# Pairing TensorE's filler work and moving the query transposes in the attention of a hybrid diffusion step

## The chip, the cores and the metric

The kernel runs on one core of a Trainium2 chip. The metric is the device time of one execution in microseconds (us). The core has five engines that run side by side and meet at semaphores: TensorE (PE, matrix products and transposes through the array), VectorE (DVE), ScalarE (ACT), GpSimd (POOL) and SyncE (SP, which issues the weight loads). Matrix products land in eight PSUM banks.

## The reference, cut to what matters

Two groups of tokens, 128 context and 512 latent tokens, go through two layers with shared weights. In each layer a projection gives the inputs of three groups of heads, and two of them are attention by softmax: six query heads with two key heads in a window (group B), and four heads with a two-dimensional neighbourhood and a learned bias (group C). The attention, cut to its core:

```python
s = jnp.concatenate([s_ctx, s_loc, snk], -1)      # keys of the context, of the window, and a sink (B)
p = jax.nn.softmax(s, -1)
o = p[..., :lc] @ v_ctx + p[..., lc:] @ v_window
x = layer_norm(alpha * x + gate_a * (concat(A, B, C) @ w_out))
h = x * (1 + scale_f) + shift_f                   # then the experts
```

The shifts, scales and gates come from a modulation, `silu(c) @ w_ada[l] + b_ada[l]`: a product of two vectors (the two groups' conditions) with a 1024 x 6144 matrix per layer. It depends on no token, so it can be computed at any time before its rows are used.

## The kernel before, in words

Tokens stand in five tiles of 128 (`NT` = 5; tile 0 is the context). The attention of a layer is a list `U` of 25 pairs of heads: 15 of group B (tile 0 to 4, three pairs each), then 10 of group C (two on the context, eight on the grid). One loop, `for i in range(len(U) + 3)`, runs over them on TensorE, and the same loop stands on VectorE and ScalarE with the work that answers it. In iteration i TensorE does, in the order of the program:

- `scores(i)`, L1246 to L1271: the scores of pair i, into two banks. VectorE then adds the bias (group C, L2284), takes the maxima (L2286), ScalarE takes the exponentials (L1836), and one iteration later VectorE divides by the sums (L2310).
- `queries(t + 1)`, L1205, behind the second pair of heads of tiles 0 to 3: the queries of the next tile, turned for its scores; ScalarE copies them out (`evac_queries`, L1805).
- in iterations 7 to 12 the keys and queries of group C (L1215, L1223).
- `turned(i - 2)`, L1281: the weights of pair i - 2, turned, which wait for L2310; ScalarE copies them out (L1851).
- `values(i - 3)`, L1307: their products with the values, which wait for that copy.
- `fill(...)`, L840: one unit of the modulation, 256 of its columns, 8 products in the program (16 instructions in the trace). `fill1` is the second part of this layer's modulation, 16 units in iterations 0 to 15; `fill2` is the first part of the next layer's, 8 units in iterations 17 to 24, in the first layer only.

So the words "unit", "pair of units" and "iteration" below mean L840 work and the turns of this loop. These products use the array in different shapes: scores 64 rows by 128 columns, queries and values 128 by 64, units 128 by 32, the other turns 128 by 128.

Iteration 16 (`MOD_READ`) holds `ada_cols`, which hands the finished modulation to VectorE. VectorE builds the router's weights from it (L2000), and in iteration 18 TensorE sums them (`router_sums`, L1338). GpSimd loads and masks the biases of group C in the same stretch (L2890).

The order of the engines is written out by hand: each engine works off its own list, and waits on semaphores. PSUM banks 0 to 6 are handed out in turn to the jobs in the order in which TensorE opens them. The weights of the units lie in a ring: SyncE issues the next load into a slot when TensorE has used the unit that held it (L724). The first two of the four units of `w_out` (the output projection behind the attention, L1384) take the slots of the seventh and eighth unit of `fill2` in the first layer, and SyncE's list is strictly in order, so that all four wait for these. When the last pair's values are done GpSimd loads the rows of the modulation, broadcast to all partitions (L2782), multiplies them (L2941 to L2944), and then takes the root that VectorE waits for (L2928, then L2355) before it adds the next tile's residual (L2371, L2373) and TensorE turns that tile for the router (L1397).

Of the kernel before, what the change touches and what calls it, by code (L numbers as in the profile page):

```python
# [24 lines left out]
SEQ, NLAT, DEPTH, PAST = 128, 512, 2, 128  # L25
# [22 lines left out]
ADA0 = 2 * D // UN  # L48
# [360 lines left out]
def program(nc, A, table):  # L409
    ev = Events(table)  # L410
    with ExitStack() as ctx:
# [407 lines left out]
        def _(eng):  # L819
# [145 lines left out]
            for l in range(DEPTH):  # L965
# [233 lines left out]
                def queries(t):  # L1199
                    bk = jobs.open("BQ", l, t)  # L1200
                    eng.wait_ge(*jobs.room())
                    for h in range(HB // 2):
                        for s in range(2):
                            at = C_QB + (h + HB // 2 * s) * HD
                            last = eng.matmul(bk[half_rows(s), h * P:(h + 1) * P], zv[:, t, at:at + HD], ident, start=True, stop=True)  # L1205
                    last.then_inc(*jobs.filled())
# [77 lines left out]
                def values(i):  # L1284
                    kind, t, h = U[i]
                    bk = jobs.open("O", l, i)
                    eng.wait_ge(*jobs.room())
                    for s in range(2):
                        eng.wait_ge(*jobs.empty("T", l, i, s))
                    vs = []  # L1290
                    for s in range(2):
                        if kind == "B":
                            vc = slice(C_VB + s * HD, C_VB + (s + 1) * HD)
                            lo, nl = b_keys(t) if t else (0, 0)
                            vs.append([zv[:, 0, vc]] if t == 0 else
                                      [b["bv"][:, s * HD:(s + 1) * HD]] + [zv[:, 1 + lo + k, vc] for k in range(nl)])
                        else:
                            hc = slice((2 * h + s) * HD, (2 * h + s + 1) * HD)
                            vs.append([zv[:, 0, C_VC:C_VC + D_C][:, hc]] if t == 0 else
                                      [c["cv"][:, hc]] + [c["vp"][:, t - 1, k, hc] for k in range(2)])  # L1300
                    if kind == "C":
                        eng.wait_ge(*ev.at("vp", l))
                    nk = n_keys(U[i])
                    for j in range(nk):
                        for half in range(2):
                            s = of_half(U[i], half)
                            last = eng.matmul(bk[half_rows(half), 0:P], vs[s][j], c["pT"][:, i % 2, s, j * P:(j + 1) * P],  # L1307
                                              start=(j == 0), stop=(j == nk - 1))
                    last.then_inc(*jobs.filled())
# [33 lines left out]
                for i in range(len(U) + 3):  # L1343
                    if i == ROUTER_SUMS:
                        router_sums()
                    if i < len(U):
                        kind, t, h = U[i]
                        scores(i)
                        if kind == "B" and h == 1 and t + 1 < NT:
                            queries(t + 1)  # L1350
                    if C_PROLOGUE <= i < C_PROLOGUE + 6:
                        if i % 2 == 0:
                            grid_keys((i - C_PROLOGUE) // 2)
                        else:
                            grid_queries((i - C_PROLOGUE) // 2)
                    if 0 <= i - 2 < len(U):
                        turned(i - 2)
                    if i >= 3:
                        values(i - 3)
                    if i == MOD_READ + 1:  # L1360
                        gates_turned()
                    if i == MIX_A:
                        mixer_a()
                    if i < MOD_READ:
                        fill(fill1, 1)
                    if i == MOD_READ:
                        ada_cols()
                    if i > MOD_READ:
                        fill(fill2, 1)
                if l + 1 < DEPTH:  # L1370
                    ada_cols()
                for i in range(len(U)):
# [206 lines left out]
        def _(eng):  # L1579
# [73 lines left out]
            for l in range(DEPTH):  # L1653
# [171 lines left out]
                for i in range(len(U) + 4):  # L1825
                    if i >= 4 and i % 2 == 0:
                        evac_o(i - 4)
                    if i < len(U):
                        kind, t, h = U[i]
                        nk = n_keys(U[i]) * P  # L1830
                        for s in range(2):
                            u = 2 * i + s
                            bk = jobs.bank("S", l, i, s)
                            eng.wait_ge(*jobs.full("S", l, i, s))
                            eng.wait_ge(*ev.at("negmax", l, i))
                            eng.activation(c["p"][:, i % 3, s, 0:nk], bk[:, 0:nk], ACT.Exp,  # L1836
                                           bias=sm[:, 0, u:u + 1], accum_out=sm[:, 1, u:u + 1]).then_inc(*jobs.freed("S", l, i, s))
                        if kind == "B":
                            eng.wait_ge(*ev.at("sinkarg", l, i))
                            eng.activation(sm[:, 2, 2 * i:2 * i + 2], sm[:, 2, 2 * i:2 * i + 2], ACT.Exp).then_inc(*act.event("esink", l, i))  # L1840
                            if h == 1 and t + 1 < NT:
                                evac_queries(t + 1)
                    if C_PROLOGUE <= i < C_PROLOGUE + 6 and i % 2 == 0:
                        evac_grid_keys((i - C_PROLOGUE) // 2)
                    if 0 <= i - 2 < len(U):
                        v = i - 2
                        nk = n_keys(U[v]) * P
                        for s in range(2):
                            bk = jobs.bank("T", l, v, s)
                            eng.wait_ge(*jobs.full("T", l, v, s))  # L1850
                            eng.activation(c["pT"][:, v % 2, s, 0:nk], bk[:, 0:nk], ACT.Copy).then_inc(*jobs.freed("T", l, v, s))  # L1851
                    if i < NT:
                        centred_squares(i)
                    if i == MOD_READ + 1:
                        gates_turned()
                    if i == MIX_A:
                        for k in (0, 2):
                            bk = jobs.bank("X", l, k)
                            eng.wait_ge(*jobs.full("X", l, k))
                            eng.activation(hTv[:, k, P:NTOK], bk[:, :], ACT.Copy).then_inc(*jobs.freed("X", l, k))  # L1860
                    if i == MOD_READ - 1:
                        ada_copy(l, ADA0)
                    if i == MOD_READ + ADA0 and l + 1 < DEPTH:
                        ada_copy(l + 1, 0)

                def choose_exps(part):
# [1232 lines left out]
```

## Time and profile before

| | us |
|---|---|
| median of 3 runs | 1566.78 (1566.05 to 1568.35) |
| span of the profiled execution | 1567.7 |
| TensorE busy in the span | 1420.1 (91%) |
| VectorE, ScalarE, GpSimd busy | 612.1, 335.2, 366.3 |
| attention of the first layer | about 284 to 397 on the span's clock |
| attention of the second layer | about 1035 to 1146 |

The span of the profiled execution lies 0.9 us above the median of the runs, within what the runs spread. Start times below are us from the span's start. In a timeline the first number is the start, the second the length of the row; instructions of one form that follow each other stand in one row with their count, and the brackets give the idle time of the engine before it and what ended that.

### The profile page before, as it was taken

Reading aid. Unit: us, or ns where it says so; the run is one execution under the profiler, and the core shown is the slowest. Engines: PE = TensorE matmul, PEld = TensorE weight load, DVE = VectorE, ACT = ScalarE, POOL = GpSimd, SP = SyncE. Lnnn points to the kernel's source line nnn. Section 1 sums busy time; section 2 is a strip of 40 time slices with the busy share of each in tenths; the row PEclk is TensorE's granted clock in tenths of the full one; section 3 lists DMA queues with packets and bytes.
Section 4 is the critical chain, followed back from the end, with each engine's and each line's share of the span. In section 5 each row is a group of like instructions: output and inputs, shape, how many; then the busy total and the mean of one; then the engine's idle time right before and its main releaser. Section 6 shows DMA issues by size and latency. Waiting matters only on the chain.

```text
span 1567.7 us, 25250 instructions
## 1 busy us (share of the span) xinstructions
PE 1420.1 (91%) x9681; PEld 1087.0 (69%) x9681; DVE 612.1 (39%) x1449; ACT 335.2 (21%) x853; POOL 366.3 (23%) x471
## 2 busy tenths in 40 slices
PE   6999999898998999995899999989798889999764
PEld 5889889665887666553588989866577766656441
DVE  1121333678278212120442133357838841212116
ACT  2211111564111111110141111146411111111002
POOL 0000025532451211111010000654256222121101
PEclk9999999999998999998999999999999999999987
DMA  9311111774818999999542011167260699999944
GB/s 382 120 65 57 45 60 39 267 290 155 320 41 316 374 414 419 419 418 377 216 128 68 33 64 51 49 208 282 89 257 39 230 370 381 419 418 419 415 183 171
DMA packets 76741, 355.37 MB, mean 227 GB/s; under 512 B 20464, under 2 KB 23792, under 8 KB 43088
## 3 DMA queue, kind: packets, MB, share of 16 engines
q1 hardware_dynamic: 43056, 292.66, 47.4%
q0 software_dynamic: 20416, 46.73, 8.2%
q10 hardware_dynamic: 13152, 14.37, 2.8%
q8 instruction: 79, 1.29, 0.3%
q14 instruction: 38, 0.31, 0.1%
HBM read 341.25 MB, written 32.07 MB: 238 GB/s over the span
## 4 chain that ended last, share of the span: by engine, by line
PE 70%; DVE 7%; DMA 7%; SPq 6%; issue 4%; POOL 3%; ACT 1%; ACTq 0%; DVEq 0%; POOLq 0%
PE bank L1148 21%; PE bank L1514 12%; PE bank L1535 6%; SPq L742 5%; PE bank L1384 4%; DMA ring<-in_w_exp 4%; PE bank L937 2%; PE bank L1132 2%; PE bank L840 2%; PE bank L1307 2%; DMA att<-mod_rows 2%; PE bank L1281 1%; PE bank L1494 1%; PE bank L1094 1%; PE bank L872 1%
## 5 line engine op out<-in xcount | busy, mean ns | idle before, releaser
L1148 PE MATMUL bank<-ring,hT 128*128 128x256 f32 (+1 forms) x1600 | 339.2, 372 | 1.1 <-DVE z L2224 1.1
L1148 PEld LDWEIGHTS bank<-ring,hT 128*128 128x128 f32 x1600 | 291.7, 191 | 37.6 <-issue 1.6
L1514 PE MATMUL bank<-z,att 128*64 128x256 f32 (+2 forms) x960 | 180.8, 397 | 13.9 <-DMA ring<-in_w_exp 10.0
L1514 PEld LDWEIGHTS bank<-z,att 128*64 128x64 f32 (+2 forms) x960 | 119.7, 152 | 52.0 <-issue 12.6
L1384 PE MATMUL bank<-ring,hT 128*128 128x256 f32 x640 | 143.0, 382 | 1.7 <-ACT hT L1821 1.1
L1384 PEld LDWEIGHTS bank<-ring,hT 128*128 128x128 f32 x640 | 121.1, 192 | 17.9 <-issue 2.0
L2671 DVE TENSOR_TENSOR att<-att,bank 128x256 f32<-128x256 f32 x36 | 15.2, 421 | 286.9 <-ACT att L1909 286.9
L3006 POOL DMA_INDIRECT expert_rows<-att,cur x36 | 37.1, 1031 | 374.7 <-DVE att L2684 365.5
L1514 PE MATMUL bank<-ring,att 128*64 128x256 f32 (+2 forms) x672 | 114.9, 405 | 4.4 <-issue 4.4
L1514 PEld LDWEIGHTS bank<-ring,att 128*64 128x64 f32 (+2 forms) x672 | 70.3, 144 | 22.2 <-issue 6.8
L1535 PE MATMUL bank<-ring,att 128*64 128x512 f32 (+2 forms) x240 | 74.2, 610 | 8.3 <-DVE att L2690 5.0
L2224 DVE COPY z<-bank 128x512 f32<-128x512 f32 (+3 forms) x35 | 20.2, 578 | 152.5 <-PE bank L1148 152.5
L1669 ACT ACTIVATE z<-bank 128x512 f32<-128x512 f32 (+2 forms) x37 | 19.0, 516 | 264.4 <-PE bank L1148 247.6
L1909 ACT ACTIVATE att<-bank 128x256 f32<-128x256 f32 x36 | 13.8, 383 | 283.9 <-PE bank L1514 283.9
L1836 ACT ACTIVATE att<-bank,sm 128x384 f32<-128x384 f32 (+2 forms) x100 | 55.4, 559 | 85.3 <-DVE sm L2289 44.9
L2684 DVE COPY att<-bank 128x512 f32<-128x512 f32 x36 | 24.9, 692 | 113.0 <-PE bank L1535 113.0
L1514 PE MATMUL bank<-hT,att 128*64 128x256 f32 (+2 forms) x240 | 51.0, 396 | 18.2 <-DMA z<-in_w_exp 14.8
L2286 DVE TENSOR_REDUCE sm<-bank 128x1 f32<-128x384 f32 (+2 forms) x100 | 50.4, 532 | 27.9 <-PE bank L1253 14.9
L2829 POOL TENSOR_TENSOR att<-z,const 128x64 f32<-128x64 f32 x64 | 23.7, 400 | 140.2 <-ACT z L1669 139.1
L1514 PEld LDWEIGHTS bank<-hT,att 128*64 128x64 f32 (+2 forms) x240 | 32.8, 153 | 32.3 <-DMA z<-in_w_exp 16.5
L1535 PEld LDWEIGHTS bank<-ring,att 128*64 128x64 f32 (+2 forms) x240 | 22.6, 142 | 45.8 <-issue 39.0
L2993 POOL DMA_INDIRECT att<-h_rows,att x36 | 38.4, 1066 | 60.3 <-PE bank L1494 23.6
(405 smaller groups left out, 2375.6 us busy)
## 6 DMA issues: line engine op xcount, KB each, us to landing
z<-in_w_exp SPq DMA_DIRECT2D x74, 1024.0 KB, 18.5
ring<-in_w_exp SPq DMA_DIRECT2D x72, 1024.0 KB, 20.4
ring<-in_w_ada SPq DMA_DIRECT2D x41, 1024.0 KB, 5.7
ring<-in_w_in SPq DMA_DIRECT2D x24, 1024.0 KB, 5.0
hT<-in_w_exp SPq DMA_DIRECT2D x24, 1024.0 KB, 24.4
att<-in_w_exp SPq DMA_DIRECT2D x12, 1024.0 KB, 7.7
ring<-in_w_out SPq DMA_DIRECT2D x8, 1024.0 KB, 9.0
z<-expert_rows ACTq DMA_DIRECT2D x16, 512.0 KB, 8.7
```

The costliest lines, as they stand in the source:

```text
L742: eng.dma_start(wslot[n], src(q)).then_inc(landed, 16)
L840: last = eng.matmul(ada_ps[32 * j:32 * j + 32, P:P + UN], cond_at(m, 2 * j + kk), w[:, 2 * j + kk, :], start=(m == 0 and kk == 0), stop=(m ...
L937: last = eng.matmul(bk[:, i * UN:(i + 1) * UN], hTv[:, k, t * P:(t + 1) * P], w[:, k, :], start=(i == 0 and k == 0), stop=(k == KD - 1), s ...
L1132: last = eng.matmul(bk[:, i * UN:(i + 1) * UN], hTv[:, k, t * P:(t + 1) * P], ws[n][:, k, :], start=(k == 0), stop=(k == KD - 1))
L1148: last = eng.matmul(bk[:, i * UN:i * UN + nw], hTv[:, k, t * P:(t + 1) * P], w[:, k, 0:nw], start=(k == 0), stop=(k == KD - 1))
L1384: last = eng.matmul(bk[:, i * UN:(i + 1) * UN], hTv[:, k, t * P:(t + 1) * P], w[2 * half + i][:, k, :], start=(k == 0), stop=(k == KD - 1))
L1514: last = eng.matmul(bank[2 + j][c * m_:(c + 1) * m_, u * DE:(u + 1) * DE], rows, wv[c][k // 4][:, k % 4, :], start=(k == 0), stop=(k == KD ...
L1535: last = eng.matmul(bank[5 + half][c * m_:(c + 1) * m_, :], e["hmT"][:, j, k * P + c * m_:k * P + (c + 1) * m_], wv[c][k][:, half * 512:(h ...
L1836: eng.activation(c["p"][:, i % 3, s, 0:nk], bk[:, 0:nk], ACT.Exp, bias=sm[:, 0, u:u + 1], accum_out=sm[:, 1, u:u + 1]).then_inc(*jobs.free ...
L2286: eng.tensor_reduce(sm[:, 0, 2 * i + s:2 * i + s + 1], bk[:, 0:nk], AX, ALU.max).then_inc(*dve.step())
L2993: eng.indirect_dma_start(e["xg"][:, j, :], None, h2_dram[l], bass.IndirectOffsetOnAxis(ap=col, axis=0), bounds_check=last_row(b_, NTOK), o ...
L3006: eng.indirect_dma_start(y_dram[l], bass.IndirectOffsetOnAxis(ap=cur[:, 2 + j:3 + j], axis=0), e["ob"][:, j, :], None, bounds_check=last_r ...
```

## The change

Three things move, in both layers' loops. The turned queries of the next tile no longer stand between scores and turned weights, but behind the values' products; ScalarE's copy of them moves behind its copies of the turned weights. The units stand two at a time behind every second pair of heads: in iterations 1, 3, ..., 15 for `fill1`, and 18, 20, 22, 24 for `fill2`. ScalarE's copy of the next layer's first modulation moves by one iteration, from 24 to 25. No instruction is added or removed.

```diff
                     if i < len(U):
                         kind, t, h = U[i]
                         scores(i)
-                        if kind == "B" and h == 1 and t + 1 < NT:
-                            queries(t + 1)
...
                     if i >= 3:
                         values(i - 3)
+                    if i < len(U) and kind == "B" and h == 1 and t + 1 < NT:
+                        queries(t + 1)
...
-                    if i < MOD_READ:
-                        fill(fill1, 1)
+                    if i < MOD_READ and i % 2 == 1:
+                        fill(fill1, 2)
                     if i == MOD_READ:
                         ada_cols()
-                    if i > MOD_READ:
-                        fill(fill2, 1)
+                    if i > MOD_READ and i % 2 == 0:
+                        fill(fill2, 2)
...
-                            if h == 1 and t + 1 < NT:
-                                evac_queries(t + 1)
...
+                    if i < len(U) and kind == "B" and h == 1 and t + 1 < NT:
+                        evac_queries(t + 1)
...
-                    if i == MOD_READ + ADA0 and l + 1 < DEPTH:
+                    if i == MOD_READ + ADA0 + 1 and l + 1 < DEPTH:
                         ada_copy(l + 1, 0)
```

On TensorE in the first layer, iteration 7 (L1246 to L1253 scores, L1205 queries, L1223 keys of group C, L1281 turned weights, L1307 values, L840 a unit):

```order
 L1246 MATMUL bank<-z 128x128 x2
 L1248 MATMUL bank<-z 128x384 x2
 L1253 MATMUL bank<-maskb,identb 128x128 x4
+L1223 MATMUL bank<-const,z 128x128 x4
+L1281 MATMUL bank<-const,att 128x128 x6
+L1307 MATMUL bank<-att,z 64x128 x6
 L1205 MATMUL bank<-const,z 64x128 x6
-L1223 MATMUL bank<-const,z 128x128 x4
-L1281 MATMUL bank<-const,att 128x128 x6
-L1307 MATMUL bank<-att,z 64x128 x6
-L840 MATMUL bank<-ring,cond 32x256 x8
+L840 MATMUL bank<-ring,cond 32x256 x16
```

The queries now stand behind the values, in the same shape of the array, and the unit behind them has become two.

On TensorE in the first layer, the last iterations of the loop, from the scores of iteration 23 (L1268, L1271) on, before:

```order
L1268 MATMUL bank<-z,att 128x128 x2
L1271 MATMUL bank<-z,att 128x256 x2
L1281 MATMUL bank<-const,att 128x128 x6
L1307 MATMUL bank<-att,z 64x128 x2
L1307 MATMUL bank<-att 64x128 x4
L840 MATMUL bank<-ring,cond 32x256 x8
L1268 MATMUL bank<-z,att 128x128 x2
L1271 MATMUL bank<-z,att 128x256 x2
L1281 MATMUL bank<-const,att 128x128 x6
L1307 MATMUL bank<-att,z 64x128 x2
L1307 MATMUL bank<-att 64x128 x4
L840 MATMUL bank<-ring,cond 32x256 x8
```

and after:

```order
L1268 MATMUL bank<-z,att 128x128 x2
L1271 MATMUL bank<-z,att 128x256 x2
L1281 MATMUL bank<-const,att 128x128 x6
L1307 MATMUL bank<-att,z 64x128 x2
L1307 MATMUL bank<-att 64x128 x4
L1268 MATMUL bank<-z,att 128x128 x2
L1271 MATMUL bank<-z,att 128x256 x2
L1281 MATMUL bank<-const,att 128x128 x6
L1307 MATMUL bank<-att,z 64x128 x2
L1307 MATMUL bank<-att 64x128 x4
L840 MATMUL bank<-ring,cond 32x256 x16
```

The seventh unit of `fill2` has moved from iteration 23 to iteration 24, next to the eighth.

## Rows read from the trace of the kernel before

**Rows 1.** Stretches: busy us of each engine (instructions), granted clock, DMA share, GB/s.

```profile
284.00:397.00 113.00, 101.71 (x1156) 66.50 (x1156) 86.28 (x265) 62.98 (x216) 43.90 (x62) 0.97 0.69 250
1107.00:1115.00 8.00, 4.65 (x33) 3.70 (x30) 7.68 (x21) 1.09 (x3) 2.73 (x3) 0.82 0.01 2
1131.00:1139.00 8.00, 6.51 (x66) 4.65 (x68) 7.52 (x21) 5.40 (x18) 0.00 (x0) 1.00 0.01 2
```

**Rows 2.** Timeline of PE, the prologue: two units of the modulation together.

```profile
28.75 1.94 PE L904 MATMUL bank<-z,cond 128*32 128x256 f32 x32
30.61 4.58 PE L937 MATMUL bank<-ring,hT 128*128 128x256 f32 x20
```

**Rows 3.** Timeline of PE, first layer, iteration 22 and the next scores.

```profile
379.75 0.49 PE L1268 MATMUL bank<-z,att 64*128 64x128 f32 x4
...
382.33 1.07 PE L840 MATMUL bank<-ring,cond 128*32 128x256 f32 x16
383.33 0.49 PE L1268 MATMUL bank<-z,att 64*128 64x128 f32 x4
```

**Rows 4.** Timeline of PE, first layer, iteration 7: the queries and what follows.

```profile
312.59 0.88 PE L1205 MATMUL bank<-const,z 128*64 128x128 f32 x12
313.40 0.66 PE L1223 MATMUL bank<-const,z 128*128 128x128 f32 x4
```

**Rows 5.** Timeline of PE, second layer, iteration 22: no unit in it.

```profile
1129.53 0.49 PE L1268 MATMUL bank<-z,att 64*128 64x128 f32 x4
...
1131.00 0.92 PE L1281 MATMUL bank<-const,att 128*128 128x128 f32 x6 [0.55 <-DVE att L2310]
1132.33 0.44 PE L1307 MATMUL bank<-att,z 128*64 128x128 f32 x4 [0.41 <-ACT att L1851]
...
1133.14 0.49 PE L1268 MATMUL bank<-z,att 64*128 64x128 f32 x4
```

**Rows 6.** Timeline of DVE, second layer: the start of iteration 21.

```profile
1127.83 0.43 DVE L2284 TENSOR_TENSOR bank<-bank,z 128x256 f32<-128x256 f32 x1 [0.39 <-PE bank L1271]
```

**Rows 7.** Waits of the first layer's attention: us in total, times, longest.

```profile
PE bank L1281 <- DVE att L2310: 1.8, 3, 0.9
...
PE bank L1307 <- ACT att L1851: 0.9, 2, 0.5
```

**Rows 8.** Timeline of DVE, first layer, iteration 14: maxima, then the division.

```profile
347.22 1.02 DVE L2286 TENSOR_REDUCE sm<-bank 128x1 f32<-128x384 f32 x2 [1.46 <-PE bank L1253]
...
348.98 0.75 DVE L2310 TENSOR_SCALAR att<-att,sm 128x384 f32<-128x384 f32 x2
```

**Rows 9.** Timeline of PE: the router's sums in both layers.

```profile
361.00 2.23 PE L1338 MATMUL bank<-att,const 128*128 128x144 f32 x16 [1.13 <-DVE hT L2269]
...
1112.42 3.73 PE L1338 MATMUL bank<-att,const 128*128 128x144 f32 x16 [2.13 <-DVE hT L2269]
```

**Rows 10.** Timeline of POOL, first layer: bias masks, loads of rows, first product.

```profile
353.37 2.48 POOL L2890 TENSOR_TENSOR att<-att,const 128x512 f32<-128x512 f32 x2 [11.51 <-DMA z<-bias_full]
...
396.17 1.08 POOL L2782 DMA_DIRECT2D z<-mod_rows  x2 [20.59 <-PE bank L1307]
...
413.39 2.35 POOL L2941 TENSOR_TENSOR att<-att,z 128x1024 f32<-128x1024 f32 x1 [13.02 <-DMA att<-mod_rows]
```

**Rows 11.** Timeline of SP, first layer: the loads of w_out.

```profile
387.15 0.33 SPq L724 DMA_DIRECT2D ring<-in_w_out  x1
...
390.72 1.80 SPq L724 DMA_DIRECT2D ring<-in_w_out  x3
```

**Rows 12.** A stretch of the first layer behind the attention: columns as in rows 1.

```profile
396.00:398.00 2.00, 1.42 (x9) 1.25 (x9) 0.80 (x5) 0.18 (x1) 1.83 (x4) 1.00 0.99 418
```

**Rows 13.** Timeline of DVE, first layer: the wait for GpSimd's root.

```profile
428.20 0.21 DVE L2355 TENSOR_SCALAR lnv<-lnv 128x1 f32<-128x1 f32 x1 [12.10 <-POOL lnv L2928]
```

**Rows 14.** Timeline of PE, first layer: start of the output projection, later turn.

```profile
396.99 17.50 PE L1384 MATMUL bank<-ring,hT 128*128 128x256 f32 x80 [0.58 <-issue]
...
431.92 1.06 PE L1397 MATMUL bank<-const,x 128*128 128x128 f32 x8 [0.95 <-DVE x L2373]
```

## The prediction

> **What bounds the kernel now.** I read the stretches first, then TensorE's timeline through both attentions, then VectorE's, GpSimd's and SyncE's at the places where TensorE waits, then the waits. In the first layer's attention TensorE is busy 101.71 of 113 us at a granted clock of 0.97, VectorE 86.28, ScalarE 62.98 [rows 1]: TensorE sets the pace, with VectorE not far behind. So it matters how much of the moved work is TensorE's own time, and how much of it is cover for VectorE and ScalarE. The second layer shows the loop without cover: it has no `fill2`, and its iteration 22 takes 3.61 us, of which 0.55 is a wait for VectorE's division and 0.41 one for ScalarE's copy [rows 5]; the first layer's iteration 22, with a unit in it, takes 383.33 - 379.75 = 3.58 us [rows 3]. A unit of 1.0 us there costs almost nothing, since it fills waits.
>
> **The change, part by part.** The clock below is the span's, i is the turn of the loop.
>
> *Two units together.* One unit between values and scores takes 383.33 - 382.33 = 1.00 us from start to start [rows 3]. Two together in the prologue take 30.61 - 28.75 = 1.86 [rows 2]. A pair of units saves 0.14, and there are 8 + 4 in the first layer and 8 in the second: 20 x 0.14 = 2.8 us of TensorE's time.
>
> *Queries beside values.* Alone they take 313.40 - 312.59 = 0.81 [rows 4]. Beside values they need no change of the array's shape; I price that as the pair's 0.14. It holds for tiles 2, 3 and 4 of each layer (tile 1's queries stand in iteration 1, which has no values): 6 x 0.14 = 0.8 us. With the pairs that is 3.6 us, the most the change can give, if all of it lay on the path.
>
> *The cover in iterations 0 to 17, both layers.* The pair makes the odd iterations long and the even ones bare. In a bare iteration the next turned weights still wait for VectorE: from the maxima of iteration 14 to the end of its division it is 348.98 + 0.75 - 347.22 = 2.51 us [rows 8]. A bare iteration of this loop is some 2.65 us (worked out below), and the short scores of group C make the step from 14 to 15 less than that, so that a wait of some 0.3 to 0.5 appears in iteration 15, and another for ScalarE's copy behind it. Against it stand 8 x 0.14 + 3 x 0.14 = 1.5 us per layer. But this stretch doesn't end on TensorE: the router's sums wait 1.13 us in the first layer and 2.13 in the second for VectorE [rows 9], and VectorE runs there beside GpSimd's bias masks, which begin when their loads land, after a wait of 11.51 us [rows 10]. Time won or lost on TensorE up to there goes into this wait. GpSimd's loads are issued after VectorE's last normalization in iteration 11, which comes somewhat earlier, since iteration 10 is now bare. Bounds per layer: -1.5 (everything comes through) to +1.0 (the waits in 13 and 15 exceed the wait that hides them). I take -0.35 for each layer, -0.7 together, nearer to nothing since the wait behind stands in both layers. The unit that leaves iteration 17 of the first layer uncovers the router's sums (2.13 instead of 1.13, as in the second layer), and comes back in iteration 18, where a wait for VectorE covers it.
>
> *The cover in iterations 19 to 27 of the first layer.* Bare iterations 19, 21, 23; pairs in 20, 22, 24. From VectorE's start in iteration 21 at 1127.83 it is 3.17 us to the turned weights of iteration 22 at 1131.00 and 4.50 to its values at 1132.33 [rows 5, 6]. A bare iteration without waits is 3.61 - 0.55 - 0.41 = 2.65. So each iteration behind a bare one loses about that 0.96 again, and the one in 20, where GpSimd's last masks slow VectorE, I put at 1.6: together 2 x 1.1 + 1.6 = 3.8, a little over 0.96 since VectorE also starts late behind a pair. Off go the three pairs' 0.42 and the waits that stand there today, 0.9 for the copies and, of the 1.8 for the divisions, one of the two that share what the longest leaves, 0.45 [rows 7], and some 0.5 in gaps too short for that list: 3.8 - 0.42 - 1.35 - 0.5 = 1.5 us more. Bounds: -0.4 (only the pairs count) to +2.4.
>
> *The loads of `w_out`.* SyncE issues the first unit at 387.15, when the seventh unit of `fill2` (iteration 23) is done, and three at 390.72, when the eighth is [rows 11]. GpSimd's loads of the modulation's rows start at 396.17, behind the last values [rows 10]: 9.0 and 5.45 us later. With both units at the end of iteration 24 the same turned weights and values of iterations 25 to 27 follow, but without the two waits that stand in them today, some 0.45 each [rows 7]: 5.45 - 0.9 = 4.5 us. The three loads lie 4.5 us ahead, the first 0.93 more (half of the 1.86), 5.5. The DMA engines run full there, share 0.99 at 418 GB/s [rows 12]. A unit is 1024 x 256 float32, 1.05 MB. Today 4.19 - 1.05 - 5.45 x 0.418 = 0.9 MB are left when GpSimd starts; then 4.19 - 5.5 x 0.418 = 1.9 MB, or 2.1 if the first load alone doesn't fill the engines in its 0.93 us: 1.0 to 1.2 MB or 2.4 to 2.9 us more in front of the rows that land at 413.39 [rows 10]. Behind these stand GpSimd's six products, the root that VectorE waits 12.10 us for [rows 13], the residual, and TensorE's turn at 431.92, which already waits 0.95 us for it [rows 14]. There is no slack in this chain, so what the rows land later the projection waits longer. Bounds 0 (the rows bound by something else) to 2.9; I take 2.4. TensorE then waits some 3.3 us in one piece. In the second layer a wait of 2.13 us was followed by products at the low level (granted clock 0.82 over the stretch [rows 1]): 16 took 3.73 instead of 2.23 us [rows 9]. Price 0 to 1.5, I take 1.0. The projection itself does not wait for the weights: the first unit has 396.99 - 387.15 = 9.8 us today [rows 11, 14] and 6.3 then, and 1.05 MB at 418 GB/s is 2.5 us. In the second layer `w_out` lies in slots free long before, and nothing of this happens.
>
> *ScalarE's moves.* Copying the queries behind the turned weights lets the values start earlier in four iterations, and delays scores two iterations on by nothing, since a whole iteration lies between. The copy of the modulation in iteration 25 is followed by `ada_cols` only behind iteration 27. Both at nothing; if they weren't hidden, 0.5 each.
>
> **Sum.** -0.7 + 1.5 + 2.4 + 1.0 = +4.2 us against the profiled execution's span of 1567.7, that is 1571.9. The span lies 0.9 above the runs' median of 1566.78; against that, 1571.0.
>
> **The rivals.** *The loads do not bite* (same). If the rows' landing keeps its 413.39 - 396.99 = 16.4 us behind the projection's start, the last two terms go: -0.7 + 1.5 = +0.8, 1567.6. For it: the first layer's projection waits only 0.95 us today, so a late issue may be made up by two requests running at once. Against it: share 0.99.
>
> *The waits give way to the saved time* (faster). At the loop's bare iterations, if VectorE and ScalarE catch up during each pair, all 3.6 us come through and no wait is added: 1563.2. For it: ScalarE and VectorE are idle 50 and 27 us of 113 [rows 1]. Against it: the waits of rows 5 stand in the second layer with VectorE doing nothing else. It decides once iterations 19 to 27 of the first layer end no later than 396.99.
>
> *The clock falls in the bare iterations* (much slower). With waits of 0.4 to 1 us every second iteration, TensorE could run at its low level: eight iterations of 3.58 us [rows 3] are 28.6, some 27 of them busy; at 3.73/2.23 that is 18 us more, and if half of it falls 9, 1580. The stretch 1131 to 1139, with waits of 0.4 to 0.55 in each iteration, shows a granted clock of 1.00 [rows 1, 5], so I give it little. The Trainium skill speaks for it: "TensorE: Matmul & The Clock Gate", section "A second HAM failure mode: psum-queue depth-cycling", has a kernel whose short idles between groups of products, as it goes round PSUM banks, made the clock fall and rise all the time; by it this change, which concentrates the idles, would lose on both layers. The trace of the second layer's last iterations does not agree with it.
>
> **How the numbers follow.** Forecast (slower, 1569.9 to 1573) 0.52; loads do not bite 0.34; faster 0.10; clock 0.04. A difference under 0.2%, 3.1 us, can't be told from none in this kernel. Slower takes the forecast and the clock, less the forecast's lower edge: 0.54; same 0.36; faster 0.10. The range reaches from inside the faster case, 1565, to the forecast with its bounds at their upper ends (+1.0 for each layer's first part, +2.4, +2.9 and +1.5 = +8.8, never all at once), of which I take 1574.5.
>
> **What would show it.** In the profile after: L840 in groups of 32 of about 1.93 us; waits of TensorE before L1281 and L1307 in iterations 20, 22 and 24 of the first layer, and none behind a pair; the projection's start about 1.2 us later than 396.99; `w_out` issued some 5 us ahead of GpSimd's loads; the wait before L1397, today 0.95, over 2.5 us. I am wrong if that wait stays under 1.5, or if the loop's last iterations get shorter.

## The result and the profile after

The change makes the kernel slower, by a little: 1572.57 us in the median of 20 runs (1566.79 to 1578.14) against 1568.07 (1563.98 to 1573.72), a ratio of 1.0028, 95% interval [1.0018, 1.0038]. The profiled execution of the changed kernel took 1578.14 us (span 1576.3), the longest of its 20, so its span can't be set against the other's. (A run's time lies some 1.9 us above its span here, 1578.14 against 1576.3, so that the span and the median of the kernel before are not one measure; what can be compared with the forecast is the difference of the medians, 4.5 us against 4.2.) TensorE is busy 1426.0 us of it (90%), where it was 1420.1. Where the first layer spends more is taken apart first.

The timelines of TensorE give five marks: the first scores (L1242), the router's sums (L1338), the start of the projection (L1384) and the third turn of a tile for the router (L1397, the first behind the disputed wait) in the first layer, and the first scores of the second. The marks of before that are not in the rows above, with the products behind the second turn (L1406, the logits):

```profile
289.37 0.80 PE L1242 MATMUL bank<-z 64*128 64x128 f32 x4 [0.75 <-issue]
...
436.69 1.95 PE L1406 MATMUL bank<-att,z 128*128 128x36 f32 x16 [0.25 <-DVE z L2383]
...
448.91 1.04 PE L1397 MATMUL bank<-const,x 128*128 128x128 f32 x8
...
1040.54 0.80 PE L1242 MATMUL bank<-z 64*128 64x128 f32 x4 [0.75 <-issue]
```

and the same of the changed kernel, with the wait and the products between them:

```profile
292.36 1.22 PE L1242 MATMUL bank<-z 64*128 64x128 f32 x8 [0.75 <-issue]
...
363.65 3.90 PE L1338 MATMUL bank<-att,const 128*128 128x144 f32 x16 [1.29 <-DVE hT L2269]
...
401.42 17.50 PE L1384 MATMUL bank<-ring,hT 128*128 128x256 f32 x80 [0.54 <-issue]
...
438.71 1.65 PE L1397 MATMUL bank<-const,x 128*128 128x128 f32 x8 [3.31 <-DVE x L2373]
440.15 4.75 PE L1384 MATMUL bank<-ring,hT 128*128 128x256 f32 x16
444.74 1.87 PE L1406 MATMUL bank<-att,z 128*128 128x36 f32 x16
...
456.89 1.04 PE L1397 MATMUL bank<-const,x 128*128 128x128 f32 x8
...
1049.91 1.22 PE L1242 MATMUL bank<-z 64*128 64x128 f32 x8 [0.75 <-issue]
```

The first scores are 2.99 us late before anything that was changed has run. From there to the third turn it is 164.53 us instead of 159.54: +4.99, made of -0.34 up to the router's sums, +1.78 from there to the projection, and +3.55 in the projection. Of the 1.78 some 0.25 is not the loop's: the router's sums took 3.90 us here instead of 2.23 [rows 9], at a granted clock of 0.57 from 363.6 to 367.6, and the next scores start 3.83 us behind the sums' start instead of 3.57. The way to the second layer adds 1.39, which holds no changed instruction.

The timeline of TensorE in iterations 20 to 22 shows the loop's part of it:

```profile
375.87 0.93 PE L1281 MATMUL bank<-const,att 128*128 128x128 f32 x6 [1.14 <-DVE att L2310]
377.20 0.44 PE L1307 MATMUL bank<-att,z 128*64 128x128 f32 x4 [0.41 <-ACT att L1849]
377.44 0.64 PE L1307 MATMUL bank<-att 128*64 128x128 f32 x8
378.00 1.93 PE L840 MATMUL bank<-ring,cond 128*32 128x256 f32 x32
379.87 0.49 PE L1268 MATMUL bank<-z,att 64*128 64x128 f32 x4
...
382.34 0.49 PE L1268 MATMUL bank<-z,att 64*128 64x128 f32 x4
382.66 0.60 PE L1271 MATMUL bank<-z,att 64*128 64x256 f32 x4
383.99 0.92 PE L1281 MATMUL bank<-const,att 128*128 128x128 f32 x6 [0.73 <-DVE att L2310]
385.33 0.44 PE L1307 MATMUL bank<-att,z 128*64 128x128 f32 x4 [0.41 <-ACT att L1849]
```

The pair takes 379.87 - 378.00 = 1.87 us, 0.13 less than two single units [rows 3]. In the iteration behind each bare one TensorE waits for the division and then for the copy, 1.14 + 0.41 in iteration 20 and 0.73 + 0.41 in iterations 22 and 24: 3.83 us in all. In the iterations behind a pair there is no such wait.

SyncE's and GpSimd's timelines show the loads, which answer to [rows 10, 11]:

```profile
395.39 2.37 SPq L724 DMA_DIRECT2D ring<-in_w_out  x4
```
```profile
400.62 1.09 POOL L2782 DMA_DIRECT2D z<-mod_rows  x2 [19.61 <-PE bank L1307]
...
420.19 2.34 POOL L2941 TENSOR_TENSOR att<-att,z 128x1024 f32<-128x1024 f32 x1 [15.37 <-DMA att<-mod_rows]
```

All four loads of `w_out` go out 5.23 us ahead of GpSimd's, and GpSimd's first product starts 19.57 us behind its first issue; it was 17.22 before. So 2.35 us of the longer wait come from there.

### The profile page after: what moved, and what is told of

It reads as the page before. It is cut to its first block, busy times and chain, and to the rows that moved or that the text cites. A ratio compares the mean times of both kernels' runs of the same rounds, so it can differ in the third digit from the quotient of the medians.

```text
span 1576.3 us, 25250 instructions
## 1 busy us (share of the span) xinstructions
PE 1426.0 (90%) x9681; PEld 1096.5 (70%) x9681; DVE 607.0 (39%) x1449; ACT 335.8 (21%) x853; POOL 365.9 (23%) x471
## 3 DMA queue, kind: packets, MB, share of 16 engines
q8 instruction: 79, 1.29, 0.3%
## 4 chain that ended last, share of the span: by engine, by line
PE 74%; DMA 8%; DVE 8%; issue 4%; POOL 3%; SPq 2%; ACT 1%; ACTq 0%; POOLq 0%; DVEq 0%
PE bank L1148 21%; PE bank L1514 14%; PE bank L1535 7%; PE bank L1384 5%; DMA ring<-in_w_exp 4%; PE bank L937 2%; PE bank L1132 2%; SPq L742 2%; PE bank L840 2%; PE bank L1307 2%; DMA att<-mod_rows 2%; PE bank L1494 2%; PE bank L1281 1%; PE bank L1094 1%; PE bank L1097 1%
## 5 line engine op out<-in xcount | busy, mean ns | idle before, releaser
L1514 PE MATMUL bank<-z,att 128*64 128x256 f32 (+2 forms) x960 | 184.3, 404 | 11.8 <-DMA ring<-in_w_exp 8.0
L1384 PE MATMUL bank<-ring,hT 128*128 128x256 f32 x640 | 144.9, 386 | 1.6 <-ACT hT L1821 1.1
L1384 PEld LDWEIGHTS bank<-ring,hT 128*128 128x128 f32 x640 | 122.5, 194 | 18.4 <-issue 1.9
L1514 PE MATMUL bank<-ring,att 128*64 128x256 f32 (+2 forms) x672 | 120.2, 424 | 5.0 <-issue 5.0
L1836 ACT ACTIVATE att<-bank,sm 128x384 f32<-128x384 f32 (+2 forms) x100 | 55.5, 560 | 86.6 <-DVE sm L2289 44.6
L1281 PE MATMUL bank<-const,att 128*128 128x128 f32 x284 | 42.7, 285 | 10.7 <-DVE att L2310 10.6
```

Source lines behind the costliest of these rows:

```text
L1281: last = eng.transpose(bk[:, j * P:(j + 1) * P], c["p"][:, i % 3, s, j * P:(j + 1) * P], ident)
L1384: last = eng.matmul(bk[:, i * UN:(i + 1) * UN], hTv[:, k, t * P:(t + 1) * P], w[2 * half + i][:, k, :], start=(k == 0), stop=(k == KD - 1))
L1514: last = eng.matmul(bank[2 + j][c * m_:(c + 1) * m_, u * DE:(u + 1) * DE], rows, wv[c][k // 4][:, k % 4, :], start=(k == 0), stop=(k == KD ...
```

## The experiments

Each was timed beside the kernel before on the same chip; its ratio goes to that. The ratio is of medians of 8 to 20 runs; the steps come from one profiled execution each. They are those between the marks: to the router's sums, to the projection, to the third turn, and their sum; last, the second layer's sums to its projection.

| kernel | ratio, 95% interval | sums | projection | third turn | together | second layer |
|---|---|---|---|---|---|---|
| before | | 71.63 | 35.99 | 51.92 | 159.54 | 33.60 |
| changed, first profile | 1.0028 [1.0018, 1.0038] | 71.29 | 37.77 | 55.47 | 164.53 | 36.29 |
| changed, second profile | 1.0020 [1.0002, 1.0038] | 70.91 | 37.53 | 53.95 | 162.39 | 34.81 |
| queries alone | 0.9992 [0.9976, 1.0008] | 71.88 | 35.84 | 51.90 | 159.62 | 35.27 |
| `fill1` alone | 0.9997 [0.9979, 1.0016] | 71.58 | 35.78 | 51.38 | 158.74 | 37.10 |
| `fill2` alone | 1.0048 [1.0031, 1.0064] | 71.94 | 37.59 | 55.28 | 164.81 | 33.80 |
| changed, four slots | 1.0009 [0.9993, 1.0024] | 72.94 | 37.48 | 50.45 | 160.87 | 35.47 |
| before, four slots | 0.9987 [0.9975, 1.0000] | 70.79 | 35.66 | 50.65 | 157.10 | 36.46 |
| changed, both waits filled | 1.0036 [1.0022, 1.0050] | 71.04 | 37.48 | 54.23 | 162.75 | 34.85 |
| changed, `fill2` single and late | 1.0029 [1.0011, 1.0046] | 70.84 | 36.96 | 55.46 | 163.26 | 36.27 |
| before, two units in 17 | 1.0006 [0.9992, 1.0020] | 72.77 | 35.97 | 50.53 | 159.27 | 36.30 |
| changed, two slots moved | 0.9997 [0.9981, 1.0013] | 71.11 | 37.77 | 50.47 | 159.35 | 36.31 |
| all but `fill2`, two slots moved | 0.9990 [0.9974, 1.0006] | 71.03 | 35.82 | 50.63 | 157.48 | 36.69 |
| changed, first wait filled | 1.0020 [1.0005, 1.0034] | 71.00 | 37.52 | 54.15 | 162.67 | 33.74 |

**Each part alone.** Queries: of the diff above, only `queries` and `evac_queries`.

> Before, with only the queries and ScalarE's copy of them moved. Theory A (the loss is made by fill2 in the first layer: its last iterations, the late loads of w_out and the low clock behind the wait): the queries alone do little; from the first scores to the projection 107.0 to 107.6 us in the first layer (before 107.62) and 105.0 to 105.5 in the second (before 105.48), the wait before L1397 stays under 1.5, the time is 1567.3 to 1568.1. Rival B (the loss comes from the queries' new place: the copies behind the turned weights make the next tile's scores late): 109 and 107.5 us as in the changed kernel, 1571 or more.

`fill1` in pairs: of the diff above, only its line.

> Before, with only fill1 in pairs (iterations 1, 3, ..., 15 of both layers). Theory A: the saved time and the new wait in iteration 15 both go into the wait for VectorE in front of the router's sums, which stand 71.3 to 71.9 us behind the first scores in both layers as before (71.63 and 71.88); time 1567.4 to 1568.1. Rival C (the pairs of fill1 move the stretch of low clock in the second layer from the router's sums, where a wait hides it, into iterations 19 to 21): there the scores take 0.80 instead of 0.49 us, the second layer's attention is 107.5 us long instead of 105.48, and the time is about 1570.

`fill2` in pairs, with ScalarE's copy one iteration later.

> Before, with only fill2 in pairs (iterations 18, 20, 22, 24 of the first layer). Theory A: nearly all of the change's loss is here: the router's sums to the projection 37.5 us (before 35.99, changed kernel 37.77), the wait before L1397 3 to 3.4 us with the turn behind it at 1.6 instead of 1.06; time 1572 to 1573.5. Rival B or C (queries or fill1): under 1570.

Queries and `fill1` leave the first layer within 0.8 us of before, and neither time can be told from it (1567.67 and 1568.10 us). `fill2` alone gives 1575.75 us, and the first layer grows by 5.27, as much as by the whole change (4.99): theory A, and rivals B and C fall as the cause of the loss. The median is above what was expected of it (1573.5 at most). The profiled execution is the fastest of its ten (1572.85), with a second layer as before (33.80), so that it can't show where the rest of the excess lies. The second layer came out longer than expected in two of the three: with the queries alone its way from the first scores to the projection took 106.93 us instead of 105.0 to 105.5, and with `fill1` 109.83, as rival C has it; two runs below, whose second layer is unchanged, take that back (36.46 and 36.30 in the last column).

**The loads of `w_out`, first attempt.** Line 567 decides which slots the units take:

```diff
-slots = range(RING - 1, RING + ZUNITS) if u[0] == 0 else range(RING)
+slots = range(RING - 1, RING + ZUNITS) if u[0] == 0 else range(STREAM)
```

> The changed kernel, with fill2's units in the four streaming slots of the ring only, so that the first two loads of w_out wait for no unit of fill2 and the other two for its fifth and sixth: all four go out before 389 on the span's clock instead of at 395.39. Theory A (the loads stand in front of GpSimd's rows of the modulation): the rows land within 13 us of their issue instead of 17.5, the wait before L1397 falls from 3.31 to under 0.5, the products behind it run at full clock (the next 16 in 3.62 instead of 4.75): 3.5 to 4.5 less than the changed kernel, 1568 to 1569. Rival D (the rows are bound by something else, and the wait is the later projection alone): wait above 2.5, 1572 to 1573.

It gave 1570.45 us. TensorE's timeline, at the second turn:

```profile
425.23 10.61 PE L1384 MATMUL bank<-ring,hT 128*128 128x256 f32 x48
435.68 1.04 PE L1397 MATMUL bank<-const,x 128*128 128x128 f32 x8
436.55 3.62 PE L1384 MATMUL bank<-ring,hT 128*128 128x256 f32 x16
```

The wait is gone and the products are fast, so rival D falls. GpSimd's first product starts 15.22 us behind its first issue instead of 19.57. But the time fell less than expected, and the router's sums came 1.65 us later than in the changed kernel: with the units' loads held back GpSimd's masks waited 4.87 us for their loads instead of 11.76, and they met VectorE's work of iteration 14 (the last section). The edit did two things.

The same edit on before:

> Before, with fill2's units in the four streaming slots only, so that w_out goes out some 7 to 10 us earlier, and nothing else. Theory A (the rows of the modulation land when w_out has passed): the rows land 2 to 3 us earlier behind their issue (before 17.22 us), the wait of 0.95 us before the second turn (L1397) goes, and no more than that is won: 0.9 to 1.3 us, inside what can be told from nothing. Rival D (the wait there belongs to the residual's own chain on VectorE): it stays at 0.95.

1566.86 us; the wait before the second turn is gone, so rival D falls here too. GpSimd's first product stands 15.41 us behind its first issue instead of 17.22, 1.8 earlier where 2 to 3 were expected. The wait before the router's sums, 1.13 us, went as well, and that was not expected; the masks came early here as well. Its interval ends at 1.0000: the nearest to an improvement here, but not shown to be one.

**The same without the side effect.** Only the last two units of `fill2` change slots:

```diff
-... if u[0] == 0 else range(RING)
+... if u[0] == 0 else range(RING if u[2] < RING else STREAM)
```

> The changed kernel, with only the seventh and eighth unit of fill2 put into other slots of the ring (those of the third and fourth, instead of the two that the first half of w_out takes); the six before them load as in the changed kernel, so that the loads of the bias masks meet the same traffic as there. w_out goes out at 380 (two units) and 388 (two) instead of 395.39. Theory A (the late loads and the slow products behind their wait are 3.6 of the first layer's 5): bias masks start 11 to 12 us behind their loads as in the changed kernel (11.76), router's sums 71 to 71.6 us behind the first scores, sums to projection 37.4 to 37.8, projection to the third turn (L1397) 50.4 to 51.0 instead of 55.47. Rival H (in the run with four slots the gain came from the held back loads of fill2, not from w_out): 53 or more.

1569.03 us. SyncE, GpSimd and TensorE:

```profile
380.04 8.41 SPq L724 DMA_DIRECT2D ring<-in_w_out  x4
```
```profile
355.21 2.50 POOL L2890 TENSOR_TENSOR att<-att,const 128x512 f32<-128x512 f32 x2 [11.34 <-DMA z<-bias_full]
...
400.23 1.09 POOL L2782 DMA_DIRECT2D z<-mod_rows  x2 [23.12 <-PE bank L1307]
...
415.47 2.34 POOL L2941 TENSOR_TENSOR att<-att,z 128x1024 f32<-128x1024 f32 x1 [11.02 <-DMA att<-mod_rows]
```
```profile
435.01 1.04 PE L1397 MATMUL bank<-const,x 128*128 128x128 f32 x8
435.88 3.62 PE L1384 MATMUL bank<-ring,hT 128*128 128x256 f32 x16
```

All as theory A has it: masks and router's sums as in the changed kernel, the loop's loss still there (37.77), and the projection's part down to 50.47. Rival H falls. The rows' first product stands 15.24 us behind their first issue instead of 19.57. By time the changed kernel then can't be told from before; beside the unedited changed kernel, timed with it (1571.22), the intervals overlap, so that it is the trace that shows the cause here, and the time does not contradict it.

**Cover or lateness.** `fill2` single again, but in iterations 18 to 25:

```diff
-                    if i > MOD_READ and i % 2 == 0:
-                        fill(fill2, 2)
+                    if i > MOD_READ + 1:
+                        fill(fill2, 1)
```

> The changed kernel, with fill2 one unit at a time in iterations 18 to 25: the cover of the last iterations comes back, but w_out goes out even nearer to GpSimd's loads (3.6 us ahead instead of 5.2 for three of its four units). Theory A (bare iterations cost the loop 1.5, the late loads the rest): from the router's sums to the projection 36.2 to 37.0 us instead of 37.77; the wait before the second L1397 stays over 2.3 and the turn behind it is slow. Rival F (pairs as such, their late end, not the bare iterations, lengthen the loop): 37.7 or more. The time by A is 1571 to 1572.5.

1571.46 us. TensorE's timeline shows the loop's part shorter (36.96) and the loads' part as bad:

```profile
390.98 0.85 PE L1281 MATMUL bank<-const,att 128*128 128x128 f32 x6 [0.48 <-DVE att L2310]
392.32 0.44 PE L1307 MATMUL bank<-att,z 128*64 128x128 f32 x4 [0.49 <-ACT att L1849]
...
393.12 1.07 PE L840 MATMUL bank<-ring,cond 128*32 128x256 f32 x16
...
397.81 7.36 PE L1384 MATMUL bank<-ring,hT 128*128 128x256 f32 x33 [0.55 <-issue]
404.79 3.62 PE L1384 MATMUL bank<-ring,hT 128*128 128x256 f32 x16
408.93 7.17 PE L1384 MATMUL bank<-ring,hT 128*128 128x256 f32 x32 [0.52 <-DMA ring<-in_w_out]
...
435.40 1.94 PE L1397 MATMUL bank<-const,x 128*128 128x128 f32 x8 [2.82 <-DVE x L2373]
437.13 4.16 PE L1384 MATMUL bank<-ring,hT 128*128 128x256 f32 x16
```

The waits of iterations 20, 22 and 24 are gone: up to the two waits of iteration 25 shown here the loop takes as long as before, 31.47 us from the sums to the second of them in both. The 0.97 us that it still lies above before are the unit that now stands in iteration 25 (393.12), where it covers no wait. So the bare iterations cost the loop, and the late loads the projection, one without the other: rival F falls. Here the projection even waits 0.52 us for its own weights.

**The slow products.** Ten products that nobody reads in front of the turn, and eight ahead of the second layer's scores of iteration 19:

```diff
+if (l, t, j) == (0, 1, 0):
+    for _ in range(10):
+        eng.matmul(ada_ps[:, P:2 * P], ident, K["ones"], start=True, stop=True, skip_group_check=True)
 eng.wait_ge(*ev.at("u", l, t))
```

> The changed kernel, with 10 idle products of TensorE (identity times ones, into a bank that nobody reads then) in its 3.31 us wait before the first layer's second L1397, and 8 in its 2.59 us wait ahead of the second layer's scores of iteration 19. Theory A (the low granted clock behind these waits is made by TensorE standing still in them): the next 16 of L1384 take 3.62 instead of 4.75, the scores of iterations 19 to 21 of the second layer 0.49 instead of 0.80, from the router's sums to the projection there 33.5 to 34.5 us instead of 36.29, and the time falls by 2.5 to 4: 1569 to 1570.5. Rival E (the clock falls on its own account, or through the whole stretch's mean load): the products change nothing, 1572 to 1573.5.

1574.04 us, not the 1569 to 1570.5 expected. Then the first filling alone, and the changed kernel again beside it:

> The changed kernel, with only the 10 idle products in the 3.31 us wait before the first layer's second L1397. Theory A (standing still makes the slow products): from that turn's start to the logits behind the 16 of L1384 4.85 us as in the run with both fillings (changed kernel 6.03), and the time 1.0 to 1.5 less than the changed kernel's in the same call. Rival I (the saved 1.2 us is taken back by a wait for VectorE further on): the products fast, the time the same.

> The changed kernel again, beside the three others on one chip, and with a second profile. Theory A: 4 to 5 us more than before; the first layer's three steps as in the first profile (71.3, 37.8, 55.5), since they come from the order; in the second layer the router's sums to the projection anywhere from 33.6 to 36.5, since that is where the low clock falls in the execution, not the change. Rival: the second layer's 36.29 comes again, and with it 2.7 us that the forecast did not have, while the first layer differs.

1572.07 and 1571.22 us. TensorE with the first wait filled (the lines moved by three: L1400 is the turn, L1409 the logits):

```profile
432.30 2.39 PE L1397 MATMUL bank<-const 128*128 128x128 f32 x20
435.55 1.09 PE L1400 MATMUL bank<-const,x 128*128 128x128 f32 x8 [0.86 <-DVE x L2376]
436.48 3.62 PE L1384 MATMUL bank<-ring,hT 128*128 128x256 f32 x16
440.41 1.95 PE L1409 MATMUL bank<-att,z 128*128 128x36 f32 x16 [0.31 <-DVE z L2386]
```

and without filling, in the second profile of the changed kernel:

```profile
434.93 1.06 PE L1397 MATMUL bank<-const,x 128*128 128x128 f32 x8 [2.98 <-DVE x L2373]
435.83 3.62 PE L1384 MATMUL bank<-ring,hT 128*128 128x256 f32 x16
439.69 1.95 PE L1406 MATMUL bank<-att,z 128*128 128x36 f32 x16 [0.24 <-DVE z L2383]
```

The second timing of the changed kernel lies 2.2 us above before, where 4 to 5 were expected, and its third step is 53.95, where 55.5 was. Filled, the products were fast in both profiles. Not filled, they were slow behind waits of 3.31, 3.12 (`fill2` alone, with a turn of 1.90 us) and 2.82 us, and fast behind this one of 2.98. So the slow products are a price of some executions. That standing still makes them agrees with these six profiles, but with one unfilled wait without them two filled ones don't show it, and rival E stays open. Filling the wait delays nothing, since the turn still waits 0.86 us for VectorE behind it, but wins at most 1.26 us in some executions, which the time does not show. The outcome is rival I's (products fast, the time the same), without the new wait that it names: up to the third turn the filled kernel takes 54.15 us, the unfilled 55.47 with slow products and 53.95 with fast ones. In the second layer the filled wait did not hold either: the scores of iteration 21 took 0.80 us all the same, and 34.85 is no less than the 34.81 and 33.74 of the two runs without it.

**Two tries for a better version.** Two units in iteration 17 of before, none in 24, four slots:

> Before, with two units of fill2 in iteration 17, where TensorE waits 1.13 us for VectorE in front of the router's sums, one each in 18 to 23, none in 24, and w_out from the free slots as in the run before. Theory A: the second unit of iteration 17 fills a wait (the wait before L1338 falls to 0.1 to 0.2), the sums to the projection take 35.0 to 35.4 instead of 35.99, the wait before the second L1397 goes: 1.6 to 2 less than before, about 1566.5. Rival G (iteration 24 without a unit gives the saving back as waits for L2310 and L1851, 0.9 us together): 0.9 to 1.2 less, as by the earlier loads alone.

1568.44 us. Theory A fails: the early masks made a wait of 2.37 us in iteration 15, the sums came at 72.77, and the loop with one unit less was no shorter (35.97), as rival G has it: in iteration 25 the waits for L2310 and L1851 are 1.28 and 0.49 us, in before 0.47 and 0.49. And queries, `fill1` in pairs, `fill2` as before, two slots moved:

> Before, with the queries beside the values, fill1 in pairs, fill2 one at a time in iterations 17 to 24 as it was, and the slots of the run above. The version that the runs so far point to. Theory A: router's sums 71.2 to 71.6, sums to projection 35.6 to 35.9, projection to the third turn 50.4 to 51.0, together 157.3 to 158.5 us in the first layer against 159.54 before: 1 to 2 less than before, if the second layer is neither better nor worse. Rival: the second layer, which has the queries and pairs too, loses in the time as it did in single profiles (197.75 and 200.65 against 196.23), and the sum is 0 to 2 more than before.

1567.44 us: the first layer as expected, 2.06 less than before, but the interval holds 1. No version is shown to beat before.

## Why the prediction was right

**Pairs and queries.** The pair saves 0.13 where 0.14 stood. The queries save less than 0.14: in iteration 7 they now take 317.58 - 316.83 = 0.75 us from start to start where 0.81 was read [rows 4]. Alone they win nothing in the first layer, and `fill1` alone 0.8.

**Iterations 0 to 17.** -0.35 was forecast for each layer; the first layer's router's sums came 0.34 earlier in one profile of the changed kernel and 0.72 in the other. Of the waits that the step named, the one in iteration 15 (0.52) is there; the one in front of the sums is 1.29 where 2.13 was named. In the second layer they came 0.67 and 0.18 earlier. The step from there to the projection is not to be told: it varies from 33.60 to 36.46 with the unchanged order of that layer, and from 33.74 to 37.10 with the changed one.

**Iterations 19 to 27.** The working had waits of 2 x 1.1 + 1.6 = 3.8 us, and the trace shows 3.83, the first 1.55 and the two others 1.14 each. From the sums to the projection it is 1.54 us more in the second profile and 1.78 in the first, 0.25 of that by the slow sums; the step says 1.5. With single units these waits go, as shown above.

**The loads.** Rows later by 2.35 and, in the second profile, 19.27 - 17.22 = 2.05 us; 2.4 was taken. The three later loads keep their lead on GpSimd's (5.23 us, 5.45 before); it is the first that lost 9.02 - 5.23 = 3.8 us of its own. The step had 4.5 us for three and 5.5 for the first: too short a lead for the three, too long a one for the first, and the two errors cancel, so that by its own estimate 4.19 - 5.23 x 0.418 = 2.0 MB were left when GpSimd began, between its 1.9 and 2.1. The wait of 3.31 was forecast as 3.3. That it is the loads is shown by moving two slots and nothing else.

**The low clock behind the wait.** 1.0 was taken between 0 and 1.5. The turn and the 16 products take 444.74 - 438.71 = 6.03 us against 436.69 - 431.92 = 4.77 before: 1.26, in the first profile; nothing in the second. Of the two other kernels with late loads and the wait unfilled, `fill2` alone has 1.26 and `fill2` single and late 0.96, so that the mean of the four profiles is 0.87: 1.0 was a fair price on the mean, and it is none that each execution pays. In the profile that pays it the first layer loses 4.99, in the other 2.85, where the sum had 4.55 (4.2 with the second layer's -0.35); 1.26 of these 2.14 us are this term, the rest lies in the other steps. The time's interval, 2.8 to 6.0 us, holds both, so that the mechanism of the loop and of the loads is borne out by their steps, while 4.5 so near to 4.2 is in part luck: the queries gave less than was priced, the second layer's part can't be told, and the term of 1.0 was 1.26 in one of the changed kernel's two profiles and nothing in the other.

**The rivals.** That the loads do not bite is refuted by the wait itself. That the waits give way to the saved time is refuted by those of iterations 20, 22 and 24. For the clock falling in bare iterations there are two stretches of the changed kernel's first profile, from iteration 19 to 24 and behind the wait of 3.31 us (length, busy us of PE, PEld, DVE, ACT, POOL, then the granted clock):

```profile
371.77:395.39 23.62, 19.79 (x236) 12.95 (x240) 17.70 (x52) 12.23 (x42) 2.77 (x3) 1.00 0.25 98
438.70:444.70 6.00, 5.99 (x24) 5.29 (x25) 5.86 (x9) 1.75 (x2) 4.30 (x2) 0.72 0.01 3
```

With waits of 0.4 to 1.14 us in every second iteration the clock stays at 1.00, the upper level; behind the wait of 3.31 the stretch has 0.72, part of it at the lower level. What the Trainium skill tells of another kernel, whose clock went up and down with short idles between groups of products ("TensorE: Matmul & The Clock Gate", section "A second HAM failure mode: psum-queue depth-cycling"), does not show behind these short waits.

## What to carry to other kernels

A filler job that costs little where it stands is cover: before it is gathered into larger pieces, count the waits that it fills, and charge each iteration left bare with them. Here three pairs saved 0.13 us each, and the loop with them took 1.5 us longer. Look also at what its end releases: here one weight slot freed later cost one of four loads its lead, and a chain without slack stood behind them; other slots for the last two fillers left no loss that can be told. An edit that frees one load early can move others; look at every queue again after it.

## What was not expected

The second layer has a stretch at the lower clock behind its router's sums whose place changes from execution to execution. In before it lay on the sums alone (16 products in 3.73 us, behind which TensorE waits anyway [rows 9]); in before with four slots, whose second layer is the same instruction for instruction, it went on to iteration 21, and the way to the projection took 36.46 us instead of 33.60; from 1117 to 1128 us the granted clock is 0.53 there and 1.00 in before. Its scores on TensorE's timeline:

```profile
1118.32 0.80 PE L1268 MATMUL bank<-z,att 64*128 64x128 f32 x4 [2.63 <-issue]
1122.00 0.80 PE L1268 MATMUL bank<-z,att 64*128 64x128 f32 x4
1127.10 0.67 PE L1268 MATMUL bank<-z,att 64*128 64x128 f32 x4
1129.75 0.49 PE L1268 MATMUL bank<-z,att 64*128 64x128 f32 x4
```

What sets the place stays open. A difference of 3 us between two single profiles is therefore no evidence here unless the step is one that the edit touches.

VectorE's small operations can take eight times as long beside GpSimd's masks. In the changed kernel with four slots the four masks ran from 347.45 to 352.40; GpSimd's timeline and VectorE's show

```profile
347.45 2.49 POOL L2890 TENSOR_TENSOR att<-att,const 128x512 f32<-128x512 f32 x2 [4.87 <-DMA z<-bias_full]
349.90 2.50 POOL L2890 TENSOR_TENSOR z<-z,const 128x512 f32<-128x512 f32 x2
```
```profile
350.00 1.20 DVE L2292 TENSOR_TENSOR sm<-sm,sinkt 128x2 f32<-128x2 f32 x1
351.12 1.30 DVE L2304 TENSOR_TENSOR sm<-sm 128x2 f32<-128x2 f32 x1
```

They take 0.16 us each in iteration 14 of before, where the masks come later. In the two other runs with four slots, whose masks began at 350.20 and 349.31, one L2304 took 1.21 and 1.24 us beside them. The turned weights of iteration 15 waited 2.81 us for the division behind them. One mask takes 2.49 / 2 = 1.25 us, about as long as each of the two; that VectorE stands still for one mask is not shown by this alone.
